# Weight slabs of two projections loaded two slabs ahead of use in place of three

### What is the reference?

```python
def decoder_layer(x, attend, retain, ...):
    x = x + 0.5 * swiglu(rmsnorm(x, g_ffn1), w1_ffn1, w3_ffn1, w2_ffn1)
    h = rmsnorm(x, g_mix)
    z = h @ w_in                                   # 1024 x 5632
    qa, ka, va, qr, kr, vr, gr, gate_a, gate_r = jnp.split(z, ...)
    oa = attend(rmsnorm(qa), rmsnorm(ka), va)      # block-sparse attention, paged cache for the samples
    o_r, s_new = retain(qr, kr, vr)                # 4 heads, a state of 128 x 128 for each sample and head
    o_r = head_groupnorm(o_r, gn_gain, gn_bias) * jax.nn.silu(gr)
    merged = sigmoid(gate_a) * (oa @ w_pa) + sigmoid(gate_r) * (o_r @ w_pr)
    x = x + merged @ w_o
    return x + 0.5 * swiglu(rmsnorm(x, g_ffn2), w1_ffn2, w3_ffn2, w2_ffn2), ka, va, s_new
```

### Which lines change?

`z_slab` gets a wait of its own ahead of the one in `load`, with k - 2 in place of k - 3, and `proj_slab` has its wait changed in the same way. The slabs of the FFNs and of `w_o` keep theirs.

```diff
@@ -405,10 +405,11 @@
                 def z_slab(m):
+                    sp.wait_ge(slab_used.sem, slab_used.after(layer, ZIN + m - 2))
                     load(layer, 0, ZIN + m, w_in_v, (0, KC), m * CW)
 
                 def proj_slab(i):
-                    sp.wait_ge(slab_used.sem, slab_used.after(layer, PROJ + i - 3))
+                    sp.wait_ge(slab_used.sem, slab_used.after(layer, PROJ + i - 2))
                     at = slot(layer, PROJ + i)[0]
```

### What did one profiled run look like?

How to read it: one execution, slowest core, us unless ns; L and a number is a source line. 1 busy time by engine, 2 the same in 40 slices (tenths; PEclk the granted TensorE clock), 3 DMA queues, 4 the chain that set the end, 5 groups by cost and what they waited for, 6 DMA issues and landing times.

```text
span 1371.3 us, 31632 instructions
## 1 busy us (share of the span) xinstructions
PE 1352.8 (99%) x13342; PEld 1283.6 (94%) x13342; DVE 843.0 (61%) x946; ACT 686.7 (50%) x674; POOL 144.5 (11%) x270
## 2 busy tenths in 40 slices
PE   8999999999999999999999999999999999999999
PEld 8999999999777999999999999999887689999998
DVE  6666555567557766665566664555665587766643
ACT  6555446544327575554465553473342464665532
POOL 1000000343333000000000000003423300000000
PEclk9999999999999999999999999999999999999999
DMA  8556555788897555555555555558879945555553
GB/s 285 184 183 208 171 174 182 238 290 291 272 328 259 182 157 184 184 179 170 173 185 184 182 167 179 179 174 264 289 247 325 337 153 164 184 181 173 168 184 97
DMA packets 241292, 284.87 MB, mean 208 GB/s; under 512 B 8144, under 2 KB 223808, under 8 KB 241184
## 3 DMA queue, kind: packets, MB, share of 16 engines
q1 hardware_dynamic: 219600, 213.53, 48.6%
q0 software_dynamic: 21216, 69.49, 14.7%
q10 hardware_dynamic: 368, 0.31, 0.1%
HBM read 275.03 MB, written 8.26 MB: 207 GB/s over the span
## 4 chain that ended last, share of the span: by engine, by line
PE 89%; DVE 4%; DMA 3%; issue 2%; ACT 1%; POOLq 0%; POOL 0%; ACTq 0%; DVEq 0%
PE ps L818 26%; PE ps L820 26%; PE ps L819 26%; PE ps L992 2%; PE ps L1003 2%; PE ps L1087 2%; DMA kv<-in_cache_v 2%; PE ps L979 1%; DVE w_lo L1389 1%; ACT w_hi L538 1%; DMA kv<-in_cache_k 1%; DMA stage<-in_x_sample 1%; PE ps L1188 0%; POOLq L475 0%; PE ps L1155 0%
## 5 line engine op out<-in xcount | busy, mean ns | idle before, releaser
L818 PE MATMUL ps<-h_hi,w_hi 128*128 128x288 f32 x2112 | 617.7, 292 | 1.0 <-DVE h_lo L1416 0.7
L819 PE MATMUL ps<-h_hi,w_lo 128*128 128x288 f32 x2112 | 604.6, 286 | 0.0
L820 PE MATMUL ps<-h_lo,w_hi 128*128 128x288 f32 x2112 | 604.5, 286 | 0.0
L1389 DVE TENSOR_TENSOR w_lo<-raw,w_hi 128x2048 fp32r<-128x2048 f32 (+1 forms) x190 | 426.7, 2246 | 209.3 <-ACT w_hi L538 209.3
L538 ACT ACTIVATE w_hi<-raw 128x2048 fp32r<-128x2048 f32 (+1 forms) x190 | 355.9, 1873 | 343.6 <-PE ps L820 340.3
L818 PEld LDWEIGHTS ps<-h_hi,w_hi 128*128 128x128 f32 x2112 | 399.6, 189 | 22.4 <-issue 19.9
L819 PEld LDWEIGHTS ps<-h_hi,w_lo 128*128 128x128 f32 x2112 | 399.9, 189 | 0.6
L820 PEld LDWEIGHTS ps<-h_lo,w_hi 128*128 128x128 f32 x2112 | 399.7, 189 | 0.0
L818 PE MATMUL ps<-arena,w_hi 128*128 128x288 f32 x704 | 201.6, 286 | 0.0
L819 PE MATMUL ps<-arena,w_lo 128*128 128x288 f32 x704 | 201.4, 286 | 0.0
L820 PE MATMUL ps<-arena,w_hi 128*128 128x288 f32 x704 | 201.3, 286 | 0.0
(11 more groups left out here) (224 smaller groups left out, 1358.3 us busy)
## 6 DMA issues: line engine op xcount, KB each, us to landing
raw<-in_w_ffn SPq DMA_DIRECT2D x103, 1024.0 KB, 5.3
raw<-in_w_in SPq DMA_DIRECT2D x44, 1024.0 KB, 6.8
kv<-in_cache_k POOLq DMA_DIRECT2D x128, 256.0 KB, 4.5
kv<-in_cache_v POOLq DMA_DIRECT2D x128, 256.0 KB, 5.3
raw<-in_w_ffn SPq DMA_DIRECT2D x32, 896.0 KB, 5.1
raw<-in_w_o SPq DMA_DIRECT2D x8, 1024.0 KB, 5.2
raw<-in_w_pr SPq DMA_DIRECT2D x8, 512.0 KB, 3.9
raw<-in_w_pa SPq DMA_DIRECT2D x8, 512.0 KB, 4.9
```

Of the source, the lines that this page charges most:

```text
L818: pe.matmul(out, w, x, start=start, stop=False)
L819: pe.matmul(out, wl, x, start=False, stop=False)
L820: return pe.matmul(out, w, xl, start=False, stop=stop)
L1389: dve.tensor_tensor(w_lo[:, at, 0:n], raw[:, at, 0:n], w_hi[:, k % 2, 0:n].bitcast(F32), ALU.subtract)\
```

### What were the times without the change?

| what | value |
|---|---|
| median of 3 runs (lowest to highest) | 1373.63 us (1372.6 to 1375.79) |
| the profiled execution's own time, its span | 1372.95 us, 1371.3 us |
| TensorE matmul (PE) busy | 1352.8 us (99%) |
| VectorE, ScalarE, GpSimd busy | 843.0 us (61%), 686.7 us (50%), 144.5 us (11%) |
| granted TensorE clock | 0.998 |
| 16 DMA engines, mean rate | 208 GB/s |
| loads of `w_in` slabs (44 of 1024 KB), issue to landing | 6.8 us median |
| loads of FFN slabs (103 of 1024 KB), issue to landing | 5.3 us median |

### Did it help?

Change in run time: +2.0%.

The changed kernel takes 1401.28 us (median of 4 runs, 1399.48 to 1402.15) against 1373.12 us for the kernel before beside it. The ratio is 1.0197, with a 95% interval of 1.0179 to 1.0214, so the changed kernel is about 2% slower, some 28 us. The profiled execution has a span of 1399.8 us, 28.5 us above the 1371.3 us of before.

The account below looks back on a forecast made before the run. The prediction took TensorE, busy 99% of the span, as the bound. About 12 us in a layer, less 1 to 2 us of cache waits, made 10 in each of two layers, 20 together: 1393 us, range 1380 to 1404.

Parts of the forecast that it names:

- The slabs themselves bear it: Input and merge projections: a 1 MB slab load lands in 6.8 us, against two slabs of TensorE work, 5.9 us or more.
- State 1, 2 to 3 us in a layer: Retention: its load, issued behind slab 17's at 360.0, lands at 371 to 372; TensorE, reading at 369.5, waits 2 to 3 us.
- State 2 and the store of state 0, 4 to 5 us in a layer: Retention: state 2 lands late, 3 us; the store of state 0 holds VectorE ahead of TensorE's operand, 1 to 2 us more.
- State 3, 4 to 5 us in a layer: Retention: its load waits for state 1's store behind slab 19's load, 14 to 15 us against a read at 9.9 us.
- Cache waits covered, 1 to 2 us less in a layer: TensorE in each layer: the new waits for states cover existing cache waits, taking 1 to 2 us off the loss.
- The rival of the prediction: DMA queue: spread-out transfers land in 7 to 8 us, states arrive in time, 1373.6 us stays; chance 0.08 for within 0.2%.

### Why the forecast of a slower kernel was right, and which of its terms were off

The main cause, first: the change does not starve TensorE of weights, it holds back the retention states that share the queue with the weights. State loads and stores stand behind the slab loads in one in-order queue, and each slab load is held until one slab of TensorE later. The state transfers behind it are held with it: in the first layer the load of state 1, behind a slab load in both kernels, leaves at 362.9 us in place of 350.5. The store of state 1, which the load of state 3 needs, left 5.5 us behind a slab load and now leaves directly behind one, with its 1 MB in front. TensorE waits 18.4 us for state loads where it waited 0. With all slabs as late but each state transfer ahead of the slab that it stood behind, the kernel took 1375.9 us in place of 1401.3 (the kernel before took 1374.3 beside the one and 1373.1 beside the other). With only the four slabs around the state transfers late (17 to 20 of the input projection) it took 1399.1 us.

**The slabs themselves bear it.** The prediction said that the later slab loads are themselves in time. It holds: waits of the slab matmuls for the low part of a slab went from 2.9 to 4.0 us, the 1.1 us added at one place ahead of the second layer's input projection. Slabs land in 6.7 us at the median.

**State 1, 2 to 3 us in a layer.** Its load was to land 11.1 us behind its issue and be needed 9.5 us behind it. Measured: 2.0 and 2.6 us added, with waits of 1.8 and 2.4 us. In the second layer it went as the prediction has it: landing in 11.4 us, needed after 9.1. In the first the size is right by luck: landing took 12.9 us, but TensorE came 11.3 us behind the issue, as it had waited for cached values on the way.

**State 2 and the store of state 0, 4 to 5 us in a layer.** State 2 was to land some 3 us after TensorE needs it, and the store to hold VectorE, and TensorE behind it, for 1 to 2 us more. This step failed: 0.5 and 0.0 us were added. The prediction took the median landing of all state loads, 11.1 us; this load landed 8.7 us behind its issue in the first layer, 0.3 us after TensorE came to it, and 7.1 us behind it in the second, with no wait. VectorE did wait for the store of state 0 (8.5 us in two waits), but TensorE had no wait behind it.

**State 3, 4 to 5 us in a layer.** The mechanism was right, that the load reuses state 1's buffer and so needs a store that now stands behind a slab load. The size fell short: 10.7 and 7.1 us were added, 17.8 us of the 28.5. It was summed as a 9.4 us store and a 5 us load. In the second layer that is what happened, 9.2 and 5.0 us, with a wait of 4.82 us. In the first the store took 11.7 and the load 6.9 us, and the wait was 9.16 us. With only the slab ahead of that store late (slab 19) the kernel took 1390.3 us, over half of the loss from one load in a layer. With the same late issue but no slab ahead of the store it took 1373.6 us: 5.1 us for the store in place of 12.6, so for this store the bytes ahead are the cost and not the later start.

**The clock behind a long wait** had no term. The two waits for state 3 left TensorE at the lower of its two levels, 1.2 GHz (granted 0.50), for some 4 and 6 us after work resumed, 240 ns between matmuls of 288 columns in place of 122.5. State 3 costs 1.5 and 2.3 us more than its waits, and nearly all of that lies in this stretch: from the read of state 3 to the next group of matmuls took 6.3 us in the first layer, before 5.0, and 7.6 us in the second, before 5.3. The Trainium skill, page "TensorE: Matmul & The Clock Gate", section "Back-to-back issue gap", puts the gap of an isolated matmul at the lower level at its columns over 1.2 GHz. For 288 columns that is 240 ns, an estimate from that page, which the trace meets.

**Cache waits covered, 1 to 2 us less in a layer.** The prediction took this off, as TensorE would wait for states in place of cached values. It did not come: the waits of the matmuls on cached values are 4.1 us after and 2.2 us before.

**What else was lost**, 5.6 us outside the states' terms, is settled only in part. Ahead of the states in the first layer 2.5 us were added: a wait for ScalarE took 1.7 us in place of 0.9, and behind a wait of 1.4 us at a matmul on cached keys, whose releaser the trace does not show, the granted clock is 0.60 for 4 us. Up to the matmuls behind the read of state 0, 1.9 us were added, where TensorE waited 2.4 us for cached values in place of 1.1. Another 1.9 us lie between the first layer's state 3 and the second layer's prompt states, 1.1 us of them the wait for the low part of a slab. With slabs 17 to 21 early again and all others late the kernel still took 1380.9 us (before 1374.3), but 4.9 us of its waits are again for states, where the late slab 16 meets the early slab 17. No run measures the late slabs outside the stretch with the states alone. Two bound them: with them late as well the kernel took 1401.3 us, with only slabs 17 to 20 late 1399.1, and with every slab late but the state transfers ahead of them it was 0.2% slower than the kernel before (interval 0.02% to 0.44%). So they cost a few us at most.

The sum came out at 20 us for 28. That the time lies inside the range given, 1380 to 1404 us, is in part luck: over both layers state 2 was put about 8.5 us too high and state 3 about 9 too low, which nearly cancel, and what is missing are the 3 us taken off for the cache waits and the 5.6 us without a term. The rival of the prediction, that spread-out transfers land in 7 to 8 us and every state is in time, came near for state 2 alone (8.7 and 7.1 us).

The Trainium skill, page "DMA: Bandwidth & Descriptors", section "Two DMAs through the same engine are not ordered", says that within one queue of one DMA engine descriptors start in order. That agrees with the trace: the store of 512 KB took 4.4 us when the slab load ahead of it had run for 5.5 of its 8.4 us, and 11.7 us directly behind a fresh one.

### What carries over to other kernels?

Before a prefetch is moved, read the whole program of the queue that issues it: the transfers behind it move too, and the one that the compute engine needs soonest, or that has a store and a load in series, sets the price. Put small transfers that something waits for ahead of large ones that have slack; here that order alone gave back 25 of 28 us. Take a landing time from the instance with the same transfers ahead of it, not from the median of the group.

### What did the hardware show that was not expected?

The landing time of one and the same 512 KB store (that of state 1) was 4.2 to 6.6 us behind a slab load issued 5.5 us ahead of it, 4.9 and 5.1 us with none ahead, and 8.7 to 12.6 us directly behind one. State loads took from 4.3 to 17.8 us; one of 17.5 us had two slabs and a state issued ahead of it within 6 us. In the first layer the same chain (slab 19, store 1, load 3) took 4.3 us longer than in the second, 18.6 against 14.3 us, with the same instructions; which traffic made the difference was not settled. And behind a wait of only 4.8 us TensorE worked at the lower clock (granted 0.50 over the next 4.6 us), and the state cost 2.3 us more than the wait, nearly half its length.
